# The third tap of a depthwise convolution computed on VectorE in place of TensorE, in an eight-core decoder trunk

### What does this kernel compute?

```python
def short_conv(u, prefix, conv_w):
    # depthwise causal width-3 conv: out[t] = sum_j w[j] * u[t - (CONV_WIDTH-1) + j]
    ext = jnp.concatenate([prefix.astype(u.dtype), u], axis=1)
    L = u.shape[1]
    y = conv_w[0] * ext[:, 0:L]
    for j in range(1, CONV_WIDTH):
        y = y + conv_w[j] * ext[:, j:j + L]
    return y, ext[:, -(CONV_WIDTH - 1):]
...
    conv_out, conv_tail = short_conv(c_g * xc, conv_prefix, conv_w)
    y_conv = jnp.einsum('blc,cd->bld', b_g * conv_out, w_br_conv)
```

### What was edited?

The two first taps stay on TensorE. VectorE takes the third: one instruction computes `u * w2 + PSUM` into an f32 scratch tile in SBUF (for the sixth tile one more instruction for the samples' columns), and the multiplication with `bg` then reads that scratch in place of PSUM. The PSUM bank is released after the first of the two. 16 diagonals are built in a pass in place of 24. The cost of a convolution step by which the attention events are spread goes from 3 to 2.

```diff
-    cost = [{"conv": 3, "mod": 10, "carry": 0}.get(s[0], 8) for s in work]
+    cost = [{"conv": 2, "mod": 10, "carry": 0}.get(s[0], 8) for s in work]
...
-    diag = sb("diag", [128, 24, 128], BF16)
+    diag = sb("diag", [128, 16, 128], BF16)
...
-            for j in range(3):
-                ins = mm(bank(b)[:, lo:Tp], diag[:, j * 8 + m, :], u_p[g.side][:, m, lo + j:j + Tp], j == 0, j == 2)
+            for j in range(2):
+                ins = mm(bank(b)[:, lo:Tp], diag[:, j * 8 + m, :], u_p[g.side][:, m, lo + j:j + Tp], j == 0, j == 1)
             if g.has_s:
-                for j in range(3):
-                    ins = mm(bank(b)[:, Tp:T].rearrange("p (s i) -> p s i", i=8), diag[:, j * 8 + m, :], u_s[:, m, :, j:j + 8], j == 0, j == 2)
+                for j in range(2):
+                    ins = mm(bank(b)[:, Tp:T].rearrange("p (s i) -> p s i", i=8), diag[:, j * 8 + m, :], u_s[:, m, :, j:j + 8], j == 0, j == 1)
...
-            emptied[b] = (v_evac, ("conv", t, l, m))
+            emptied[b] = (v_evac, ("taps", t, l, m))
...
+        conv_user = {0: None, 1: None}
...
         def convolved(t, l, m):
-            s, lo = TL[t].side, TL[t].lo(l)
+
+            g, lo = TL[t], TL[t].lo(l)
+            s, Tp = g.side, g.Tp
+            pv, tv = bank(bank_of["conv", t, l, m]), tmpc[:, m % 2, :]
+            w2 = vecsT[:, row(48, l) + m:row(49, l) + m]
             dve.wait_ge(ps_full, "conv", t, l, m)
+            if conv_user[m % 2]:
+                dve.wait_ge(v_evac, "conv", *conv_user[m % 2])
+            conv_user[m % 2] = (t, l, m)
+            ins = e.scalar_tensor_tensor(out=tv[:, lo:Tp], in0=u_p[s][:, m, lo + 2:Tp + 2], scalar=w2, in1=pv[:, lo:Tp], op0=ALU.mult, op1=ALU.add)
+            if g.has_s:
+                v_evac.done(ins)
+                ins = e.scalar_tensor_tensor(out=seqs(tv[:, Tp:T]), in0=u_s[:, m, :, 2:10], scalar=w2, in1=seqs(pv[:, Tp:T]), op0=ALU.mult, op1=ALU.add)
+            v_evac.done(ins, ("taps", t, l, m))
+            dve.wait_ge(v_evac, "taps", t, l, m)
             dve.wait_ge(a_evac, "bg", t, l, m)
-            v_evac.done(tt(big[s][:, 16 + m, lo:T], bank(bank_of["conv", t, l, m])[:, lo:T], big[s][:, 16 + m, lo:T], ALU.mult), ("conv", t, l, m))
+            v_evac.done(tt(big[s][:, 16 + m, lo:T], tv[:, lo:T], big[s][:, 16 + m, lo:T], ALU.mult), ("conv", t, l, m))
...
-            for j in range(3):
+            for j in range(2):
                 for c in range(NCH):
                     col = row(32, l) + j * 8 + c
                     ins = ts(diag[:, j * 8 + c, :], identb[:], vecsT[:, col:col + 1], ALU.mult)
```

### What does the profiler show before the change?

One profiled execution on the slowest core, in us unless ns is written; L12 is line 12 of the kernel. 1 busy time (PEld: TensorE's weight loads), 2 busy tenths in 40 slices (PEclk: granted clock), 3 DMA queues, 4 the chain that ended last, 5 costly groups with the idle time before them and its releaser, 6 DMA issues.

```text
span 2529.1 us, 45624 instructions; the slowest of 8 cores (2513.7 to 2529.1 us)
## 1 busy us (share of the span) xinstructions
PE 2424.2 (96%) x16704; PEld 1440.9 (57%) x16704; DVE 1067.3 (42%) x2295; ACT 1010.5 (40%) x1905; POOL 247.7 (10%) x470
## 2 busy tenths in 40 slices
PE   6999999999999999999999999999998999998997
PEld 4555566656677555556555556655555665555564
DVE  1355530536540436551235563053646215464512
ACT  3443532444442444352354363244434324444421
POOL 1111111111101000010100001100010100000000
PEclk9999999999999999999999999999999999999999
DMA  9876789888757984557644445675453655545451
GB/s 189 137 123 96 123 134 150 139 131 129 138 88 117 218 148 73 88 83 123 101 84 76 92 84 91 110 194 98 84 93 67 119 104 92 99 66 91 75 100 58
DMA packets 75654, 278.48 MB, mean 110 GB/s; under 512 B 8688, under 2 KB 9840, under 8 KB 75376
## 3 DMA queue, kind: packets, MB, share of 16 engines
q0 software_dynamic: 67104, 244.35, 58.5%
q1 hardware_dynamic: 8336, 31.21, 4.0%
HBM read 509.60 MB, written 14.17 MB: 207 GB/s over the span
## 4 chain that ended last, share of the span: by engine, by line
PE 80%; DVE 7%; DMA 5%; issue 3%; ACT 3%; DVEq 0%; POOL 0%; ACTq 0%; POOLq 0%; SPq 0%
PE pall L544 80%; DMA wslot<-w_in 3%; DVE att L979 2%; DVE hu L979 2%; DVE big L979 2%; DVE hu L1008 1%; DMA att<-xin 1%; DMA wslot<-w_ff 1%; DMA kvp<-att 1%; ACT hu L875 1%; ACT L863 1%; ACT big L874 1%; DVE xT L979 0%; ACT rstd L863 0%; ACT rstd L865 0%
## 5 line engine op out<-in xcount | busy, mean ns | idle before, releaser
L544 PE MATMUL pall<-hu,wslot 128*128 128x384 bf16 (+1 forms) x7776 | 1301.4, 325 | 30.0 <-DVE hu L979 8.5
L544 PEld LDWEIGHTS pall<-hu,wslot 128*128 128x128 bf16 x7776 | 751.7, 98 | 540.0 <-issue 92.9
L544 PE MATMUL pall<-big,wslot 128*128 128x384 bf16 (+3 forms) x5512 | 889.9, 318 | 13.8 <-DVE big L979 13.5
L544 PEld LDWEIGHTS pall<-big,wslot 128*128 128x128 bf16 x5512 | 525.6, 98 | 346.2 <-issue 30.3
L979 DVE TENSOR_TENSOR big<-big 128x384 bf16<-128x384 bf16 (+2 forms) x481 | 168.9, 353 | 326.4 <-ACT big L901 306.1
L901 ACT ACTIVATE big<-pall 128x384 bf16<-128x384 f32 (+1 forms) x384 | 179.2, 481 | 249.7 <-PE pall L544 248.0
L979 DVE TENSOR_TENSOR hu<-hu,rstd 128x384 f32<-128x384 f32 (+1 forms) x192 | 103.7, 540 | 327.6 <-ACT rstd L865 327.4
L979 DVE TENSOR_TENSOR big<-pall,big 128x384 bf16<-128x384 f32 (+1 forms) x288 | 156.0, 543 | 125.0 <-PE pall L544 122.7
L874 ACT ACTIVATE sqr<-pall 128x384 bf16<-128x384 f32 (+1 forms) x96 | 46.3, 482 | 376.3 <-PE pall L544 376.3
L1266 POOL DMA_DIRECT2D wslot<-w_ff x192 | 101.8, 532 | 876.2 <-PE pall L544 876.1
L979 DVE TENSOR_TENSOR att<-att,Etab 128x1024 bf16<-128x1024 f32 (+1 forms) x144 | 171.0, 1190 | 26.9 <-ACT att L915 26.7
(11 more groups left out here) (87 smaller groups left out, 1083.7 us busy)
## 6 DMA issues: line engine op xcount, KB each, us to landing
wslot<-w_ff POOLq DMA_DIRECT2D x192, 512.0 KB, 9.9
wslot<-w_in POOLq DMA_DIRECT2D x150, 512.0 KB, 9.7
wslot<-w_ada POOLq DMA_DIRECT2D x48, 512.0 KB, 12.4
wslot<-w_brc POOLq DMA_DIRECT2D x24, 512.0 KB, 7.5
wslot<-w_bra POOLq DMA_DIRECT2D x24, 512.0 KB, 5.5
wslot<-w_o POOLq DMA_DIRECT2D x24, 512.0 KB, 6.5
xT<-xin SPq DMA_DIRECT2D x12, 768.0 KB, 15.7
yout<-xT SPq DMA_DIRECT2D x24, 384.0 KB, 11.7
```

The lines of the kernel that those rows point to most:

```text
L544: return pe.e.matmul(out, lhsT=lhsT, rhs=rhs, start=start, stop=stop, **kw)
```

### How long did it take before?

| what | before |
|---|---|
| time, median of 3 runs | 2530.58 us (2529.84 to 2551.24) |
| the profiled execution | 2530.64 us |
| span of its slowest core | 2529.1 us (the cores: 2513.7 to 2529.1) |
| TensorE matmuls busy | 2424.2 us, 96% of the span, 16704 instructions |
| VectorE busy | 1067.3 us, 42%, 2295 instructions |
| ScalarE busy | 1010.5 us, 40%, 1905 instructions |
| GpSimd busy | 247.7 us, 10% |
| chain that ended last | PE 80%, DVE 7%, DMA 5%, issue 3%, ACT 3% |
| mean busy share of the DMA engines over the span | 0.63 |
| granted TensorE clock, by core | 0.991 to 0.994 of full speed |

### What happened to the run time?

New time over old: 1.0174, so slower.

The changed kernel took 2592.98 us (median of 5 runs); the ratio to before is 1.0174, with a 95% interval of 1.0123 to 1.0225. Ratios, and the medians of the later timings, leave out the runs in which the cores of a die ran at a clearly lower clock. In the profiled execution two cores, 0 and 1, ran with a granted TensorE clock of 0.96 and needed 2591.2 and 2601.8 us, while the six others stood at 0.983 to 0.984 and needed 2546.5 to 2558.3 us. Each of the four runs behind the ratio has such a pair. Causes are read here from the other six, since a later timing didn't show a pair: with all cores at 0.980 to 0.987 the changed kernel took 2565.10 us, 1.0124 (1.0100 to 1.0149) of before. It is slower either way.

What follows compares the result with a forecast made beforehand. The prediction took TensorE to set the end, with 80% of the span on its matmuls. A gain of 15.6 us from fewer matmuls less 12 us of stalls gave -4 us: 2527 us, between 2514 and 2550.

Steps and rivals of the forecast that it cites:

- The gain on TensorE: Convolution stretch: each matmul taken out is worth its issue time, 0.167 us at 384 columns, 15.6 us at most in all.
- Where it would hurt: Branch projection's first tile needs the eighth convolution tile; VectorE, nearly full at 14.6 of about 15.1 us, will run behind.
- I put the stall at about 1 us in each of the 12 blocks, 12 us: TensorE's stall at the branch projection behind a late VectorE, losing most of the gain: 12 us in all.
- The sum itself: Whole kernel: TensorE's gain of 15.6 us less the 12 us stall, -4 us, giving 2527 us.
- The rival that was named: VectorE's backlog makes attention's probabilities late; TensorE waits 3 us a block, 36 us in all, 2551 us; no own chance given.

### Why was the prediction wrong?

It said 2527 us, between 2514 and 2550, as a gain of 15.6 us on TensorE less 12 us of waits. The time was 2593 us, or 2565 us in the second timing, outside the range on the slow side. **The main cause: VectorE's new instruction makes it end each convolution block late, and TensorE, which has only seven matmuls to do between the block's last tap and its eighth chunk, waits there 34.0 us in all on one core in place of 8.1. After these waits it runs stretches at half its clock; over the span the clock withholds 23 us more than before (mean of the cores).** With VectorE's instruction alone added to the kernel before, the loss was there in full (2574.16 us); with it taken out of the changed kernel, the time was 2515.38 us.

What held:

- The gain on TensorE, 0.167 us for each of 72 matmuls of 384 columns and less for the shorter ones, 15.6 us in sum: with VectorE's instruction taken out of the changed kernel the mean core was 14.2 us shorter than before.
- Where it would hurt: the branch projection's first tile, with VectorE nearly full. That is the place of the new waits, and in the 16 us up to a block's eighth chunk VectorE was busy 14.32 us, against 10.73 before.

What failed:

- *"I put the stall at about 1 us in each of the 12 blocks, 12 us"*: this is the step that broke. It measured 25.9 us more than before on one core, 2.2 us a block. Two things were left out of it. First, the instruction is not 0.555 us of work but more time: it takes 0.607 us, and the product behind it needs its result, so that VectorE stands 0.17 us idle between them (in all the new instructions took 60.6 us, where some 50 were put). From one tap to the next, 1010.30 less 1009.04 in the trace of the changed kernel, a chunk takes 1.26 us with nothing between; in the kernel before a product holds VectorE some 0.5 us until the next instruction starts. For 8 chunks that is 6 us more of VectorE, where eight times 0.555 us is 4.4, while TensorE's block got 1.3 us shorter. Second, the estimate set a block's mean load against its length, and at the block's end the order counts: an attention product of 1.22 us stands before the seventh chunk and another before the eighth, so that TensorE waits for a product, a tap and a gate in a row, 2.07 us for the eighth chunk alone. The kernel before has the same order, but there VectorE still had time: it waited 0.48 us for TensorE before the seventh chunk. How much each of the two makes, no run separates.
- The sum itself, a gain of 15.6 us less a stall, took a matmul to be worth its issue time on TensorE. That holds where TensorE comes last. At a block's end VectorE now does, and a shorter TensorE only comes earlier to its wait. With the new instruction and the old spread of attention, the kernel took 2575.52 us without the 112 matmuls and 2574.16 us with them; without them the waits of a mean core were 122.5 us in place of 113.7, and the clock withheld 44.9 us in place of 36.6.
- A term that the sum didn't hold: the clock. Before, TensorE's one wait of 0.90 us at this place was followed by full speed, 0.172 us a matmul. After the change it stood 0.93 us, did one matmul, stood 2.07 us, and the next nine matmuls took 0.32 us each, at a granted clock of 0.59 over 4 us, which is mostly the lower of its two levels, 1.2 GHz. Over the span of a mean core that is 43 us withheld against 20. The Trainium skill (TensorE: Matmul & The Clock Gate, Part 1, "What's actually happening") says of this clock that "the default state is throttled, and activity releases the throttle". The traces agree: in the 12 us behind the last taps of the blocks, on one core, the clock withheld nothing in the kernel before and 20.2 us in the changed one, where TensorE had stood. With VectorE's instruction taken out, or with the branch projections behind both blocks, it was nothing there again. That the clock's loss follows from the waits is read from this coming and going together; no run changes one without the other.
- The rival that was named, 36 us of waits through late attention products and 2551 us, had the size of the waits more nearly right, but its way was another: TensorE waited for the convolution's own chunks, not for the attention's probabilities.

One part of the change that the prediction passed over made it cheaper: spreading the attention by a cost of 2 for a convolution step. With the cost of 3 the changed kernel took 2575.52 us, 1.8% over the runs of before beside it; with 2 it took 2565.10 us, 1.2% over its own (intervals 1.0166 to 1.0196 and 1.0100 to 1.0149).

And the change's idea was sound: with both tiles' branch projections put behind both convolution blocks, so that TensorE has at least some 10 us of other matmuls after a block's end, the changed kernel took 2504.82 us, 1.0% under before, while that order alone brought the kernel before only to 2526.54 us, 0.3% under the runs beside it. VectorE has no less to do there; only its reader stands further off.

### What carries over to other kernels?

Work moved from the engine that sets the end to one with idle time costs nothing only where its reader stands far enough behind: look at how late the other engine is at the moment of the read, in the order of its own queue, and not at its share of a window. Count a chain of two dependent instructions by the distance from start to start, with the gap between them. And count a wait of TensorE twice when it may lower the clock, once as the wait and once as the slow matmuls behind it: here the second term (23 us over a mean core) was nearly as large as the first (28 us).

### What did the runs show of the hardware?

- VectorE's `scalar_tensor_tensor` on 384 columns, bf16 from SBUF and f32 from PSUM, took 607 ns where a `tensor_tensor` of the same shapes took 555 ns; on 256 columns 473 and 421 ns. So it took 52 ns more at either width. The first wrote f32, the second bf16.
- Two neighbouring instructions of VectorE without a dependency overlap a little: the gate's product began at 1013.47, took 0.56 us, and the next instruction began at 1013.95, 0.48 us later. With a dependency and a semaphore between them the second began 0.17 us after the first's end. The Trainium skill (VectorE: DVE Perf Modes, "The DRAIN you can't avoid") finds for a chain of copies that "the semaphore costs nothing extra here". In this trace a pair with the wait costs about 0.25 us more than a pair without it (0.17 us idle and 0.08 us of lost overlap); the dependency and the semaphore weren't taken apart.
- Reading an operand from f32 SBUF in place of f32 PSUM didn't make the product faster: 558 against 555 ns.
- Waits of the same length were followed by different clocks. In the changed kernel the nine matmuls behind a last wait of 2.07 us took 2.96 us, with a granted clock of 0.59 (1016 to 1020 us on core 2). With VectorE's instruction added alone to the kernel before, the nine behind a last wait of 2.06 us took 1.62 us, with a granted clock of 1.00 (1442 to 1446 us on core 2). Ahead of the last wait stood one of 0.93 us in the first case and one of 1.33 us in the second, each with one matmul between.
